# Two small activation tiles of a gated-MLP kernel move to another place in SBUF

## The edit

`hhi` and `hlo`, each 128 partitions x 512 float32 (2048 bytes in a partition), are declared after `stat` instead of after `ya`. SBUF is given out in the order of declaration. The tensors ahead of them in the list before take 107,520 bytes in a partition, so `hhi` began there; it now begins some 43,000 bytes further on, right below `arena`. The tensors from `x` to `stat` each move down by 4096 bytes, and `arena` stays where it was. No instruction, size, wait or transfer is added, removed or reordered.

```diff
         xa = sb("xa", [P, KT, 2 * TOK], F32R)
         ya = sb("ya", [P, KT, 2 * SEQ], F32R)
-        hhi = sb("hhi", [P, 2, 256], F32R)
-        hlo = sb("hlo", [P, 2, 256], F32R)
         x = sb("x", [P, TT, D])
         gain_row = sb("gain_row", [P, D])
...
         eps = sb("eps", [P, 1])
         stat = sb("stat", [P, 40])
+        hhi = sb("hhi", [P, 2, 256], F32R)
+        hlo = sb("hlo", [P, 2, 256], F32R)
         arena = sb("arena", [P, ARENA])
```

## The program it belongs to

```python
h = h + (silu(a @ w_gate) * (a @ w_up)) @ w_down          # first block
h = swiglu(rmsnorm_2(x, norm_ffn1_pre), w_ffn1_in, w_ffn1_out)   # second block, twice
def swiglu(x, w_in, w_out):
    gate, up = jnp.split(x @ w_in, 2, axis=-1)
    return (jax.nn.silu(gate) * up) @ w_out
```

## Where the time went without the edit

| | |
|---|---|
| median of 3 runs | 869.29 us (864.9 to 870.34) |
| profiled execution: own time, span | 864.9 us, 863.1 us |
| mean granted TensorE clock | 0.992 of full speed |
| TensorE matmul busy | 838.9 us, 97% |
| TensorE weight load busy | 777.2 us, 90% |
| VectorE busy | 467.1 us, 54% |
| ScalarE busy | 396.4 us, 46% |
| DMA | 141.47 MB, mean 164 GB/s |

### One profiled run, no edit

The page is one execution under the profiler, slowest core; times in us unless marked ns, Lnnn a source line. Parts: engine busy times, 40 slices in busy tenths (PEclk is TensorE's granted clock), DMA queues, the critical chain, the costliest instruction groups (busy, mean ns, idle before and its releaser), DMA issues.

```text
span 863.1 us, 14310 instructions
## 1 busy us (share of the span) xinstructions
PE 838.9 (97%) x5869; PEld 777.2 (90%) x5869; DVE 467.1 (54%) x529; ACT 396.4 (46%) x496; POOL 19.7 (2%) x24
## 2 busy tenths in 40 slices
PE   6999999999999999899999999899998999999997
PEld 6978987899999999799999999799996999999996
DVE  6654545654555454654454455757776645445544
ACT  6434554644333445733344434636456534444333
POOL 0000000000000000000000000000330000000000
PEclk9999999999999999899999999999999999999999
DMA  7622122354555555264555554452345355554531
GB/s 303 232 98 86 61 99 97 121 222 181 178 187 184 194 194 173 91 223 176 191 194 194 183 174 178 129 181 107 128 153 182 147 195 194 194 185 174 186 135 49
DMA packets 20656, 141.47 MB, mean 164 GB/s; under 512 B 2432, under 2 KB 2688, under 8 KB 3984
## 3 DMA queue, kind: packets, MB, share of 16 engines
q1 hardware_dynamic: 20048, 138.92, 44.8%
q0 software_dynamic: 576, 2.10, 0.7%
HBM read 139.96 MB, written 1.05 MB: 163 GB/s over the span
## 4 chain that ended last, share of the span: by engine, by line
PE 97%; ACT 1%; DVE 1%; DMA 1%; issue 0%; DVEq 0%; SPq 0%; ACTq 0%
PE ps L1208 95%; DMA ident<-ident_in 1%; ACT squared L607 0%; ACT squared L596 0%; PE ps L1362 0%; ACT stat L621 0%; DVE x L1039 0%; PE ps L1560 0%; PE ps L1341 0%; ACT stat L623 0%; PE ps L1365 0%; DVEq L260 0%; DVE diag L1035 0%; PE ps L1537 0%; SPq L525 0%
## 5 line engine op out<-in xcount | busy, mean ns | idle before, releaser
L1208 PE MATMUL ps<-xa,whi 128*128 128x256 f32 (+1 forms) x2816 | 510.9, 284 | 0.0
L1208 PEld LDWEIGHTS ps<-xa,whi 128*128 128x128 f32 x2816 | 438.7, 190 | 4.3 <-issue 1.0
L858 DVE TENSOR_TENSOR wlo<-raw,whi 128x2048 fp32r<-128x2048 f32 x128 | 294.3, 2299 | 196.6 <-ACT whi L586 196.3
L1208 PE MATMUL ps<-xa,wlo 128*128 128x256 f32 (+1 forms) x1408 | 395.5, 283 | 0.0
L586 ACT ACTIVATE whi<-raw 128x2048 fp32r<-128x2048 f32 x128 | 244.4, 1909 | 95.4 <-PE ps L1208 95.4
L1208 PEld LDWEIGHTS ps<-xa,wlo 128*128 128x128 f32 x1408 | 265.2, 188 | 0.0
L1208 PE MATMUL ps<-whi,hhi 128*128 128x512 f32 x240 | 93.4, 389 | 0.0
L1208 PE MATMUL ps<-wlo,hhi 128*128 128x512 f32 x240 | 93.4, 389 | 0.0
L1208 PE MATMUL ps<-whi,hlo 128*128 128x512 f32 x240 | 93.4, 389 | 0.0
L743 ACT ACTIVATE hhi<-arena 128x512 fp32r<-128x512 f32 x30 | 19.0, 635 | 107.2 <-PE ps L1208 95.2
L737 ACT ACTIVATE arena<-ps 128x512 f32<-128x512 f32 x33 | 19.7, 598 | 100.8 <-PE ps L1208 100.8
(11 more groups left out here) (167 smaller groups left out, 439.4 us busy)
## 6 DMA issues: line engine op xcount, KB each, us to landing
raw<-wstream SPq DMA_DIRECT2D x129, 1024.0 KB, 4.8
gain_row<-rows_in POOLq DMA_DIRECT2D x4, 512.0 KB, 4.0
const<-const_in SPq DMA_DIRECT2D x1, 1192.0 KB, 10.4
x<-x_in SPq DMA_DIRECT2D x2, 512.0 KB, 4.1
out<-x SPq DMA_DIRECT2D x4, 256.0 KB, 2.0
small<-small_in SPq DMA_DIRECT2D x1, 152.0 KB, 5.9
ident<-ident_in SPq DMA_DIRECT2D x1, 64.0 KB, 4.5
arena<-meta_in SPq DMA_DIRECT2D x1, 64.0 KB, 4.4
```

Of the source, the lines that this page charges most:

```text
L858: nc.vector.tensor_tensor(wlo[slot][:], raw[slot][:], whi[slot][:].bitcast(F32), ALU.subtract).then_inc(lo_ready, 1)
L1208: return nc.tensor.matmul(o, lhsT, rhs, start=start, stop=stop, skip_group_check=True)
```

## Expected

The prediction took TensorE's matmuls to bound the kernel; 720 x 0 us for the loads on the path, with 0.09 us of writes off it, summed to 0 us, so 868.8 us, range 863.5 to 873.5 us.

## On the chip

Slower: a run takes 0.6% more time than it did.

| | before | after |
|---|---|---|
| median of 13 runs each | 868.62 us (864.59 to 871.39) | 874.73 us (868.85 to 876.6) |
| ratio after to before | | 1.006, 95% interval 1.0042 to 1.008 |
| profiled execution: span | 863.1 us | 871.1 us |
| TensorE matmul busy | 838.9 us | 846.9 us |

The account below looks back on a forecast made before the run.

Parts of the forecast that it names:

- TensorE sets the end: Whole kernel: TensorE matmuls make up 97% of the chain of waits that ended last.
- the writes by ScalarE and VectorE: Writes of hhi (30, at most 3 ns each, 0.09 us off the path) and hlo (more than 4 us of slack).
- the other tensors could move by 4096 bytes: Tensors from x to stat: all move by the same offset, and no row showed a duration that would change.
- 720 x 0 for the loads: Weight loads reading hhi and hlo as stationary operand, 188 ns each: their new place adds 0 us on the path.
- some 30 ns of slack: Down unit: matmuls start about 0.22 us apart, so a load beside them could grow some 30 ns before it showed.
- A change within 1%: Whole kernel: chance 0.85, against 0.07 for faster and 0.08 for slower by over 1%.
- The way to a slower end that was named: Start of hhi off a large power of two doubles loads to 376 ns: 112 us more, about 981 us.

## Afterwards

### Why the prediction was wrong

The main cause of the slowdown, shown by the runs: `hhi` and `hlo`, the stationary operands of 720 matmuls with 512 moving columns, no longer start at the same place modulo 512 bytes as the weights that move past them (the difference between the two starts left a remainder of 0 before and leaves 352 now), and TensorE then starts such a matmul every 234.3 ns instead of every 226.7 ns. 720 x 7.6 ns = 5.5 us; the measured ratio is 1.006 (5.2 us of 868.62). With the moved tiles shifted another 160 bytes, so that the remainder is 0 again, the kernel took 867.26 us beside 866.95 us for the kernel before, and the distance was 226.7 ns.

- That TensorE sets the end held: matmuls are 97% of the chain in both traces, and a few ns on each matmul went into the time undiminished.
- That the writes by ScalarE and VectorE would neither change nor matter held: 633 ns and 693 ns after, 635 and 692 before. That the other tensors could move by 4096 bytes without a cost held too: they lie in the same places in the run at 867.26 us.
- The step that failed is "720 x 0 for the loads": the 720 weight loads that read the moved tiles were put at no cost because each seemed to have some 30 ns of slack beside the moving columns. In the trace of before the pace does go with the moving columns, 226.7 ns with 512 on `hhi` and 120.2 ns with 256 or 272 on `xa`, but the columns alone don't set it: the recorded load stayed at a median of 188 ns, and the distance from one matmul to the next grew by 7.6 ns on average all the same. The slack of the load said nothing about it, since where the two operands lie relative to one another acts on the pace (226.7 to 234.3 ns here) without a longer load in the record.
- So the forecast of 868.8 us missed by these 5 to 6 us, and its range (863.5 to 873.5 us), drawn from the spread of runs before, ended below the 874.73 us measured. A change within 1%, given 0.85, is what came, but not for the reason given: the cost is small, and it isn't nothing.
- The way to a slower end that was named, a start off a power of two that doubles each load (about 981 us), had the right instructions and the wrong mechanism. The old start, 124,032, is a multiple of 128 and of no larger power of two. With the tiles 64 bytes past their old start, on a multiple of 64, the distance was 233.1 ns; with the weights and everything behind them moved by 64 bytes together it was 226.7 ns and 867.5 us, at the same start of `hhi`. And with all weights moved 32 bytes, the 4224 matmuls that load them didn't slow down (120.2 to 119.4 ns).

Why the relative place matters isn't settled by these runs. The rows show that a weight load runs beside the moving stream (before, the loads at 202.14 and 202.37 us, 0.19 us each, lie inside the matmuls that start at the same times and are recorded with 0.39 us), and that inside the 30 down units the distance is 226 or 227 ns throughout before the change, where the two starts agree modulo 512 bytes. In the changed kernel it follows a repeating pattern (231, 237, 237, 231, 234, 235, 233 ns), the same to within 1 ns in all 30 units, though from unit to unit ScalarE is busy for 36 to 71% of the time and VectorE for 26 to 63%. What happens in the chip behind these distances isn't shown: no run looked at the memory itself.

Open: whether a difference of 256 bytes would be free too (differences of 32, 64, 352 and 384 weren't); and what the rule is for matmuls with 256 moving columns. The rows of `xa` that those read are 2176 bytes apart, so before the change their starts differed from those of the weights by 0, 128, 256 and 384 bytes in turn, modulo 512. In the gate and up units of that trace the mean distance by row of `xa` alternated, 117.5, 120.3, 117.5, 120.3 ns and so on; with all weights moved 32 bytes it was 117.1 to 118.9 ns. So the place seems to act there too, but no run compares all rows in step with all rows out of step.

### What to carry to other kernels

Moving a tile in SBUF cost time here, on a path that TensorE fills (226.7 ns a matmul in step, 232.2 to 234.3 ns out of step): where the moving operand has 512 columns, keep the tiles that serve as stationary and moving operands of the same matmuls at starts that agree modulo 512 bytes (every slice of them starts at a multiple of 512 bytes in its tile here), for instance by declaring the tensors of odd sizes behind them, and after a change in the list of allocations compare the distances between matmul starts, not only the durations of loads. Slack of an overlapped instruction, read as pace minus duration, says only how much longer it could last; here it was 227 - 188 = 39 ns for the load, and the pace grew by 7.6 ns with the load still at 188 ns. And where a difference of some us is in question, take it from the groups that the change touches: the two profiled spans here differ by 8.0 us, of which 5.4 are the change.

### What the runs showed that was not expected

- With 512 moving columns, the pace of a matmul depends on the difference between the starts of its operands: 226.7 ns where it is a multiple of 512 bytes, 232.2 to 234.3 ns at remainders of 32, 64, 352 and 384 bytes, with a weight load recorded at a median of 187 to 188 ns in all.
- With all weights moved 32 bytes, the matmuls with fewer moving columns (256, and 272 in some) became a little faster, 120.2 to 119.4 ns; for three rows of `xa` in four, at least, the two starts had differed modulo 512 bytes before already.
- The first 168 matmuls, none of which reads the moved pair, took 25.84 us in the profiled execution before and 29.88 us in the one after, and 27.6 to 28.1 us in those of six other placements.
